# Two first streams on the raw operand, a softplus in three parts, and transfers moved to ScalarE's queue

### What is the reference?

```python
def rms_norm(x, g):
    xf = x.astype(jnp.float32)
    y = xf * lax.rsqrt(jnp.mean(xf * xf, axis=-1, keepdims=True) + EPS)
    return (y * g.astype(jnp.float32)).astype(x.dtype)

def compress(kv, pe, w1, w2):
    b, s, g, d = kv.shape
    ch = kv.reshape(b, s // CMP_STRIDE, CMP_STRIDE, g, d)
    nc = s // CMP_STRIDE - CMP_RATIO + 1
    blocks = jnp.concatenate([ch[:, r:nc + r] for r in range(CMP_RATIO)], axis=2)
    blocks = blocks + pe[None, None, :, None, :]
    hid = jax.nn.silu(jnp.einsum('bnlgd,lde->bnge', blocks, w1))
    return jnp.einsum('bnge,ef->bngf', hid, w2)

# first block, for each layer
h = rms_norm(x, norm_g[l])
proj = h @ w_in[l]
q, kv, g_logits, z_a, uv, z_b, merge_logits = jnp.split(proj, SPLIT_IDX, axis=-1)
o_a = nsa_attention(...) * jax.nn.silu(z_a)      # calls compress on k_c and v_c
o_b = spatial_gating(...) * jax.nn.silu(z_b)
merged = g_a * (o_a @ w_up_a[l]) + g_b * (o_b @ w_up_b[l])
x = x + merged @ w_out[l]
x = x + jax.nn.sigmoid(x @ w_ple_gate[l]) * (p[l] @ w_ple[l])

# second block: an even layer (SSD and convolution) and an odd one (neighbourhood attention)
dt = jax.nn.softplus(dt_raw.astype(jnp.float32) + bias.astype(jnp.float32))
log_a = dt * (-jnp.exp(a_log.astype(jnp.float32)))
u = val * jax.nn.sigmoid(gate)                   # conformer branch: product, then a convolution of 31 taps
```

### What does the change do?

The raw transpose of x, times the gain row, becomes the operand of the streams kvc and qa. Their sums are multiplied by the inverse root when VectorE moves them out of PSUM (before, ScalarE copied them). The normed operand is built beside these streams, for qb and what follows. ScalarE squares the second half of x after the splits of chunks 0 and 1, then issues the 13 parameter transfers (before: SyncE) and the 15 transfers of the compression weights (before: GpSimd), and then goes on with the splits of chunk 2. x is loaded by halves of its columns rather than its rows. The five semaphores of the compression become one counter. Softplus is cut in three, run at chunks 1, 2 and 3 of gg, and the convolution's parts move back by up to one chunk.

```diff
-FILL = 4
+FILL = 5
...
+        X_PARTS = [(tt, half) for half in range(2) for tt in range(2)]
...
-                for src, r, n in srcs:
-                    nc.sync.dma_start(PR[r:r + n, :], src).then_inc(S("params_landed"), 16)
...
-            load_stream(sp_eng, "kvc", between=load_params)
-            for n in ("qa", "qb", "kvs"):
+
+            for n in ("kvc", "qa", "qb", "kvs"):
...
-            load_w1(0)
-            load_w1(1)
             pool.wait_ge(S("pc_ready"), 4)
             side("qa")
 
-            pool.wait_ge(S("xT_copied"), 7)
+            pool.wait_ge(S("xT_copied"), 4)
+            pool.wait_ge(S("x_diag"), 4)
...
+            def x_split_hi(g_):
+                act.wait_ge(S("h1_psum"), g_ + 2)
+                for t in range(4 * g_, 4 * g_ + 4):
+                    nc.scalar.activation(MH[:, t, 0:S1], x_psum(g_)[:, t % 4, :], ACT.Copy, scale=GC[:, t:t + 1]).then_inc(S("xh_ready"), 1)
+
+            x_square(0)
+            x_square(1)
+            act.wait_ge(S("x_diag"), 1)
+            x_split_hi(0)
+            x_split_hi(1)
             split_hi(act, 0, 0)
+            x_split_hi(2)
+            split_hi(act, 0, 1)
+            x_split_hi(3)
+            split_hi(act, 1, 0)
+            split_hi(act, 1, 1)
+            x_square(2)
+            x_square(3)
+
+            def load_w1(j):
+                nm = "kv"[j]
+                landed = S(f"w1_landed_{nm}")
+                for half in range(2):
+                    o = slice(HD * half, HD * (half + 1))
+                    nc.scalar.dma_start(W1[j][o], A[f"cmp_w1_{nm}"][0].rearrange("(l b) d e -> b d l e", b=2)[half]).then_inc(landed, 16)
...
+                    for b in range(2):
+                        nc.scalar.dma_start(peT[o, j, b], A[f"cmp_pe_{nm}"][0].rearrange("(l b) d -> b d l", b=2)[b],
+                                            allow_slow_non_contiguous=True).then_inc(landed, 16)
+                for half in range(2 - j):
+                    nc.scalar.dma_start(W2[j][0:HD, HD * half:HD * (half + 1)], A[f"cmp_w2_{nm}"][0]).then_inc(landed, 16)
...
+                for src, r, n in srcs:
+                    nc.scalar.dma_start(PR[r:r + n, :], src).then_inc(S("params_landed"), 16)
...
+            load_params()
+            act.wait_ge(S("x_squared"), 4)
+            load_w1(0)
+            load_w1(1)
+
+            def x_root(i):
+                if i == 0:
+                    act.wait_ge(S("factor_ms"), 2)
+                    nc.scalar.activation(ms[:, 6:8], ms[:, 4:6], ACT.Sqrt).then_inc(S("factor_rt"), 2)
...
+            def h1_hi(g_):
                 act.wait_ge(src_ready, g_ + 1)
-                nc.scalar.activation(op(MH, S1)(g_), h1_psum(g_), ACT.Copy).then_inc(mh_ready, 1)
-                if g_ == 0:
-                    split_hi(act, 0, 1)
-                if g_ == 2:
-                    split_hi(act, 1, 0)
-            split_hi(act, 1, 1)
-
-            side("kvc", copy_to(qkvT[:, 8:12], ACT.Copy, S1))
-            side("qa", copy_to(qkvT[:, 0:4], ACT.Copy, S1, scale=HD ** -0.5))
+                act.wait_ge(half_done, 2 * ST["qa"].end - 2 if g_ < 2 else 2 * ST["qa"].end)
+                nc.scalar.activation(op(MH, S1)(g_), H1[g_], ACT.Copy).then_inc(mh_ready, 1)
+
+            def h1_early(i):
+                if i == 3:
+                    h1_hi(0)
+                    h1_hi(1)
+
+            side("kvc", extra=x_root)
+            side("qa", pre=h1_early)
+            h1_hi(2)
+            h1_hi(3)
+            act.wait_ge(acc_free, ST["qb"].p0)
             side("qb", copy_to(qkvT[:, 4:8], ACT.Copy, S1, scale=HD ** -0.5),
-                 extra=lambda i: silu_hidden(0) if i == 0 else None)
+                 extra=lambda i: silu_hidden(0) if i == 1 else None)
...
+            def x_split_lo(g_):
+                for t in range(4 * g_, 4 * g_ + 4):
+                    dve.wait_ge(S("xh_ready"), t // 2 * 2 + 2)
+                    V.scalar_tensor_tensor(out=ML[:, t, 0:S1], in0=x_psum(g_)[:, t % 4, :], scalar=GC[:, t:t + 1],
+                                           in1=MH[:, t, 0:S1].bitcast(F), op0=ALU.mult, op1=ALU.subtract).then_inc(S("xl_ready"), 1)
...
+            x_split_lo(0)
+            raw_copy(0)
+            x_split_lo(1)
+            x_split_lo(2)
+            x_split_lo(3)
+            raw_copy(1)
+            raw_copy(2)
+            raw_copy(3)
+            dve.wait_ge(S("x_squared"), 4)
...
+            def x_evac(base, scale):
+                def evac(j, par):
+                    V.scalar_tensor_tensor(out=qkvT[:, base + 2 * j:base + 2 * j + 2, :], in0=ps[:, pairof(par), 0:S1], scalar=scale,
+                                           in1=rstd[:, 0:S1].unsqueeze(1).to_broadcast([P, 2, S1]), op0=ALU.mult, op1=ALU.mult) \
+                        .then_inc(acc_free, 1)
+                return evac
...
+            side("kvc", x_evac(8, 1.0), extra=h1_first)
+            side("qa", x_evac(0, HD ** -0.5), pre=h1_rest, extra=raw_x)
+            h1_lo(2)
+            h1_lo(3)
...
             def softplus():
-                dve.wait_ge(S("sp_exp"), 2)
+                dve.wait_ge(S("sp_exp"), 3)
...
+            def softplus_series():
                 v.sync()
...
+            def softplus_end():
...
                     dt_bias()
                 if i == 1:
                     softplus()
-                for k in {2: (0,), 3: (1,), 4: (2, 3), 5: (4,), 6: (5, 6), 7: (7,), 8: (8, 9)}.get(i, (i + 1,) if 9 <= i < 14 else ()):
+                if i == 2:
+                    softplus_series()
+                if i == 3:
+                    softplus_end()
+                for k in {3: (0,), 4: (1, 2), 5: (3,), 6: (4, 5), 7: (6,), 8: (7, 8), 9: (9, 10)}.get(i, (i + 1,) if 10 <= i < 14 else ()):
                     if k % 4 == 0:
...
+            def multiply_x(c, n):
+                p = c // 2
+                o = ps[:, 2 * (p % 2) + n, 0:S1]
+                if p >= 2 and c % 2 == 0 and n == 0:
+                    pe.wait_ge(acc_free, p - 1)
+                if c == 0 and n == 0:
+                    pe.wait_ge(S("xT_copied"), 1)
+                if c == 2 and n == 0:
+                    pe.wait_ge(S("xT_copied"), 3)
+
+                def tile_wait(sem, t):
+                    if c < 2 and n == 0:
+                        pe.wait_ge(S(sem), t + 1)
+
+                pe.wait_ge(hi_ready, 2 * c + n + 1)
+                for k in range(8):
+                    t = 8 * (c % 2) + k
+                    tile_wait("xh_ready", t)
+                    T.matmul(o, hi8[c % 2][:, k, n * P:(n + 1) * P], MH[:, t, 0:S1], start=(c % 2 == 0 and k == 0), stop=False)
+                for k in range(8):
+                    t = 8 * (c % 2) + k
+                    tile_wait("xl_ready", t)
+                    T.matmul(o, hi8[c % 2][:, k, n * P:(n + 1) * P], ML[:, t, 0:S1], start=False, stop=False)
+                lo_wait(pe, c, n)
+                for k in range(8):
+                    mm = T.matmul(o, lo8[c % 2][:, k, n * P:(n + 1) * P], MH[:, 8 * (c % 2) + k, 0:S1], start=False,
+                                  stop=(c % 2 == 1 and k == 7))
+                mm.then_inc(half_done, 1)
...
-            for i in range(4):
-                stream_pe(pe, "kvc", need="h1", lo=i, hi=i + 1)
-                raw_x(i)
-            stream_pe(pe, "qa")
+            for c in range(ST["qa"].end):
+                for n in range(2):
+                    multiply_x(c, n)
+                if c == 2:
+                    rstd_rows()
+            raw_x(3)
+            stream_pe(pe, "qb", need="h1", hi=2)
             pe.wait_ge(S("pc_ready"), 4)
-            stream_pe(pe, "qb", hi=1)
             hidden(0)
-            stream_pe(pe, "qb", lo=1, hi=2)
+            stream_pe(pe, "qb", lo=2, hi=3)
             pe.wait_ge(S("hid_act"), 1)
```

More of the change, by code:

```diff
@@ L133 @@
 BUILT = {n: i + 1 for i, n in enumerate(["masks_ready", "tri_built", "ends_zeroed", "ends_clear", "vm_zeroed"])}
+CMP_PSUM = {n: i + 1 for i, n in enumerate(["kc", "sc", "vc", "gates", "pct"])}
 class Steps:
@@ L203, in build @@
         xnat = ar(14336, 2, D)
-        hnat = ar(0, 2, D)
+        sq_out = ar(2048, 4, 1024)
+        H1 = [ar(at, 4, S1) for at in (1024, 3072, 4096, 8640)]
         NGR = ar(18432, P)
@@ L529, in split_op_dve, with x_psum @@
             nc.vector.tensor_tensor(lo(g), src(g), hi(g).bitcast(F), ALU.subtract).then_inc(ml_ready, 1)
-        def h1_psum(g):
-            return ps[:, 2 * g:2 * g + 2, :].rearrange("p b (a n) -> p (b a) n", a=2)
+        X_BANK = (0, 4, 2, 6)
+        X_PARTS = [(tt, half) for half in range(2) for tt in range(2)]
+        def x_psum(g):
+            return ps[:, X_BANK[g]:X_BANK[g] + 2, :].rearrange("p b (a n) -> p (b a) n", a=2)
         def op(t, NT, n=4, tile0=0, off=0):
@@ L592, in _ @@
             nc.sync.dma_start(NGR[0:DT], A["norm_g"].rearrange("a (t n) -> (a t) n", t=DT)).then_inc(S("norm_g_landed"), 16)
-            for part in range(4):
```

(159 more changed lines are left out.)

1 line of the change is left out of this document (removed).

### What did one profiled run look like?

One profiled execution on the slowest core, in us unless ns is written; L12 is line 12 of the kernel. 1 busy time (PEld: TensorE's weight loads), 2 busy tenths in 40 slices (PEclk: granted clock), 3 DMA queues, 4 the chain that ended last, 5 costly groups with the idle time before them and its releaser, 6 DMA issues.

```text
span 2228.4 us, 42710 instructions
## 1 busy us (share of the span) xinstructions
PE 2191.6 (98%) x18291; PEld 2152.3 (97%) x18291; DVE 1506.5 (68%) x2603; ACT 1085.9 (49%) x1603; POOL 419.1 (19%) x349
## 2 busy tenths in 40 slices
PE   7999999999999999999999999999999999999998
PEld 7999999999999999989999989999999999999998
DVE  5555666664565567667999988769846447777564
ACT  4345555554544455344334566555545454444443
POOL 5110000000000000078788500471001011100000
PEclk9999999999999999999999999999999999999999
DMA  7865545656555665545555566566555555555662
GB/s 218 196 121 186 152 152 179 186 166 194 176 186 188 189 189 171 163 151 173 169 171 175 178 174 167 170 187 189 180 180 171 168 169 171 167 161 153 207 188 95
DMA packets 378791, 385.86 MB, mean 173 GB/s; under 512 B 14086, under 2 KB 371862, under 8 KB 378408
## 3 DMA queue, kind: packets, MB, share of 16 engines
q1 hardware_dynamic: 374394, 378.54, 55.9%
q0 software_dynamic: 2464, 3.21, 1.6%
q10 hardware_dynamic: 1744, 1.38, 0.2%
HBM read 380.72 MB, written 4.12 MB: 173 GB/s over the span
## 4 chain that ended last, share of the span: by engine, by line
PE 90%; DVE 5%; DMA 2%; ACT 1%; issue 1%; SPq 1%; POOL 0%; ACTq 0%; DVEq 0%
PE ps L480 28%; PE ps L490 27%; PE ps L485 27%; DMA raw<-in_w_in_dram 2%; DVE wlo L431 1%; PE ps L2668 1%; PE ps L2717 1%; ACT whi L424 1%; PE ps L2513 1%; PE ps L2484 0%; PE ps L2496 0%; PE ps L2737 0%; DVE op_lo L562 0%; DVE arena L2013 0%; DVE arena L2002 0%
## 5 line engine op out<-in xcount | busy, mean ns | idle before, releaser
L424 ACT ACTIVATE whi<-raw 128x1024 fp32r<-128x1024 f32 (+1 forms) x688 | 723.6, 1056 | 896.7 <-PE ps L490 860.3
L431 DVE TENSOR_TENSOR wlo<-raw,whi 128x1024 fp32r<-128x1024 f32 x550 | 670.6, 1228 | 461.9 <-ACT whi L424 460.8
L480 PE MATMUL ps<-op_hi,whi 128*128 128x256 f32 (+1 forms) x5440 | 787.6, 287 | 11.8 <-DVE arena L1832 5.5
L485 PE MATMUL ps<-op_lo,whi 128*128 128x256 f32 (+1 forms) x5440 | 773.4, 284 | 1.1 <-DVE op_lo L1766 0.6
L490 PE MATMUL ps<-op_hi,wlo 128*128 128x256 f32 (+1 forms) x5440 | 771.4, 284 | 0.4 <-POOL wlo L431 0.3
L480 PEld LDWEIGHTS ps<-op_hi,whi 128*128 128x128 f32 x5440 | 706.6, 189 | 21.5 <-issue 6.6
L485 PEld LDWEIGHTS ps<-op_lo,whi 128*128 128x128 f32 x5440 | 707.3, 189 | 1.7 <-DVE op_lo L1766 0.8
L490 PEld LDWEIGHTS ps<-op_hi,wlo 128*128 128x128 f32 x5440 | 705.7, 188 | 0.8 <-POOL wlo L431 0.5
L431 POOL TENSOR_TENSOR wlo<-raw,whi 128x1024 fp32r<-128x1024 f32 x134 | 323.6, 2419 | 1052.6 <-ACT whi L424 1052.3
L1895 DVE SCALAR_TENSOR_TENSOR ps<-arena,param_cols,ps 128x257 f32<-128x257 f32 (+6 forms) x448 | 183.4, 490 | 0.4
L884 POOL TENSOR_TENSOR arena<-arena,dt_nat 128x128 f32<-128x128 f32 x44 | 19.8, 480 | 193.4 <-DMA arena<-bias_by_column 193.4
(11 more groups left out here) (396 smaller groups left out, 1350.5 us busy)
## 6 DMA issues: line engine op xcount, KB each, us to landing
raw<-in_e_w_in_dram SPq DMA_DIRECT2D x96, 1024.0 KB, 5.4
raw<-in_w_in_dram SPq DMA_DIRECT2D x84, 1024.0 KB, 5.3
raw<-in_o_w_in_dram SPq DMA_DIRECT2D x64, 1024.0 KB, 5.8
raw<-in_e_w_out_dram SPq DMA_DIRECT2D x32, 1024.0 KB, 5.4
raw<-in_w_out_dram SPq DMA_DIRECT2D x16, 1024.0 KB, 5.3
raw<-in_w_ple_gate_dram SPq DMA_DIRECT2D x16, 1024.0 KB, 5.4
raw<-in_o_w_out_dram SPq DMA_DIRECT2D x16, 1024.0 KB, 5.3
arena<-cum_rows SPq DMA_DIRECT2D x16, 544.0 KB, 6.4
```

Source lines behind the costliest of these rows:

```text
L424: nc.scalar.activation(hi_view(c, n), half_view(raw[c % RING], c, n), ACT.Copy).then_inc(hi_ready, 1)
L431: own.tensor_tensor(lo_view(c, n), half_view(raw[c % RING], c, n), hi_view(c, n).bitcast(F), ALU.subtract).then_inc(lo_sem[kind], 1)
L480: nc.tensor.matmul(o, hi8[c % 2][:, k, n * P:(n + 1) * P], MH[:, t, off:off + NT], start=(i % cpp == 0 and k == 0 and not (joint and n)), ...
L485: nc.tensor.matmul(o, hi8[c % 2][:, k, n * P:(n + 1) * P], ML[:, t, off:off + NT], start=False, stop=False, skip_group_check=joint)
```

### How long did it take before?

| measure | value |
|---|---|
| median of 3 runs | 2227.95 us (2227.87 to 2228.74) |
| the profiled execution's own time | 2230.12 us |
| its span | 2228.4 us |
| PE, PEld busy | 98%, 97% |
| DVE, ACT, POOL busy | 68%, 49%, 19% |
| granted TensorE clock, mean | 0.995 |
| 18.27 to 34.36 us: PE busy, granted clock | 14.19 of 16.09 us, 0.79 |
| 34.36 to 80 us: PE busy, granted clock | 44.03 of 45.64 us, 1.00 |
| transfers from 20 to 27.5 us | 28 packets, 0.20 MB, 27 GB/s |

### What happened to the run time?

Slower: a run takes 0.95% more time than it did.

The changed kernel takes 2250.39 us (median of 4 runs, 2249.27 to 2252.57), the kernel before 2228.34 us beside it (2227.87 to 2229.06). The ratio is 1.0095, 95% interval 1.0083 to 1.0107: about 22 us slower. The profiled executions have spans of 2249.3 and 2228.4 us, 20.9 us apart.

A forecast was written before the change was run, and what follows sets the result against it. The kernel was taken as bound by TensorE nearly everywhere, so time moves only where TensorE waits. Sum: 2228 + 14 (late chunk 2) + 1.5 (clock) - 5.5 (softplus) = 2238 us, range 2220 to 2252.

The forecast's parts named there:

- ScalarE is held by the issue of its own transfers: At the start, ScalarE issues 13 parameter and 15 compression transfers before splitting chunk 2; the first compression transfers stop it about 14 us.
- ScalarE free near 49 us, chunk 2 at 50: At the start: 22 + 4 + 14 = 40 us, then a dozen finely cut issues; chunk 2 at about 50, not 35.65, loss 14 us.
- 1.5 us for a clock that falls: At the start, TensorE's clock falls in the pause before chunk 2, costing about 1.5 us more.
- Nothing between chunk 2 and the stage of dt, where the softplus stands: Time moves only where TensorE waits; the change touches two such places, the start and the dt stage, so no term between.
- Softplus, minus 5.5 us: At the dt stage, cutting the softplus puts the first gate pair's product ahead of series and end; TensorE's 5.5 us wait goes.
- The start on the raw operand would alone be worth about 8 us: At the start, first products on raw transposes begin about 13.8 us, two chunks done near 27; alone worth about 8 us.

### Why was the prediction right in direction and too small?

The prediction had the kernel slower, at 2238 us; it took 2250.39, so the loss was 22 us and not 10. The main cause is the place of the compression weights. Their 15 transfers, issued by ScalarE behind the parameters, hold its sequencer until 55.39 us, and TensorE stands still for 30.1 us before chunk 2, the third 1 MB chunk of the weights (they count from 0). With these transfers alone on GpSimd's queue again, TensorE's wait for chunk 2 was gone, one of 11.5 us for chunk 4 came in its place, and the kernel took 2235.14 us: 15.3 of the 22 us.

- **ScalarE is held by the issue of its own transfers.** Right. ScalarE sat idle for 33.2 us, released by nothing but its own sequencer. The wall that the parameters made on SyncE's queue (13.9 us for one issue) stood on ScalarE's too: 18.3 us. With the weights put ahead of the parameters the same pair issued in 3.9 us and the kernel took 2242.21 us. On this mechanism the Trainium skill ("DMA: Bandwidth & Descriptors", section "Issuing engines are not separate DMA queues") says that issuing takes sequencer time that is usually small beside the transfer. The parameters took about 0.3 us each to issue; two transfers of 4 KB behind them took 18.3 us, which is not small, and the measurement decides.
- **ScalarE free near 49 us, chunk 2 at 50.** This is the term that failed, by its size. The prediction added up 22 us, 4 for the parameters, 14 for the stop behind them and 9 for the finely cut transfers. ScalarE was free at 55.4 us, and chunk 2 began at 56.6. The 4 us were not spent: the parameters had been issued from 16.3 to 20.6 us, beside ScalarE's own operations, and the weights' transfers began at 22.2. But the stop was 18.3 us and not 14, and the finely cut transfers took 14 us behind it (20.3 us for all 15 when nothing stood in front of them) and not 9. The loss there was 20.9 us, not 14.
- **1.5 us for a clock that falls.** It was 2.4 us: after the pause of 30.1 us the first 24 products of chunk 2 ran at about half speed, at a granted clock of 0.50.
- **Nothing between chunk 2 and the stage of dt, where the softplus stands.** This failed too: a term of 5.3 us was missing. The change builds the key blocks, the operand of the compression, on VectorE just before they are used, where the kernel before had them 4.1 us ahead. TensorE waits 3.8 us for them, and the 32 products behind the wait take 1.5 us more than before. The wait is there in all three kernels with the raw start that were tried beside the change, wherever the transfers stood. That it goes when the blocks are built earlier was not tried.
- **Softplus, minus 5.5 us.** TensorE's wait for the first gating product behind the softplus went as said (5.5 to 0.4 us). So did 1.9 us of slow products behind the wait, which the prediction had left out: 42 in 7 us at a granted clock of 0.73, where 58 go at 1.00. In the kernel before, with this part of the change alone, 2221.41 us against 2228.38: 7.0 us.
- **The start on the raw operand would alone be worth about 8 us.** Wrong by omission. TensorE did start at 14.4 us and was through with two chunks at 26.5, but the gain needs chunk 2 to be there. With both groups of transfers in their old places chunk 2 landed as late as before, TensorE waited 9.7 us for it, and the kernel took 2229.61 us: as long as before (interval of the ratio 0.9995 to 1.0014), though the shorter softplus is in it. So this start, with its key blocks, costs 8 us as it stands, and the trace shows it directly: TensorE reaches the first key-score products 8.2 us later than in the kernel before.
- **What was not in the sum: the parameters slow the weights' transfers from another queue.** With only the parameters on ScalarE's queue the kernel took 2235.14 us, with them back on SyncE's 2229.61: 5.5 us. The size is rough, as the runs of the two kernels overlap and their intervals touch; in the traces TensorE reaches the first key-score products 3.3 us apart. The mechanism is clearer. The 1 MB transfer of chunk 4 took 24.4 and 29.3 us to land with the parameters under way on ScalarE's queue, and 7.9 us in a kernel that issued them only after 42 us. That agrees with the Trainium skill ("DMA: Bandwidth & Descriptors", section "Issuing engines are not separate DMA queues"), by which transfers from all issuing engines run on the same 16 DMA engines.

The whole 22 us split into 15.3 for the weights' place, 5.5 for the parameters' place and about 8 for the raw start with its later key blocks, less 7.0 for the softplus. Each of these is the difference of two neighbours in one row of kernels, so that they add up is no proof, and another order of the steps could share them out otherwise. The traces give a second account, at a step that all these kernels share: at the first key-score products the changed kernel is 28.6 us behind the kernel before, of which 17.1 belong to the weights' place, 3.3 to the parameters' and 8.2 to the raw start.

What stays open: why an issue stops (the traces show the stop, not its reason), and why the finely cut transfers stop a second time, for 6.3 us, with no parameters ahead. A weight chunk from SyncE's queue was under way when that stop began; that it is the reason was not tried. Nor was the kernel with the compression weights on ScalarE's queue and only the parameters back on SyncE's. How much of the 15.3 us needs both groups on one queue is known only from the changed order on it, which saved 8.2 us.

### What carries over to other kernels?

A transfer's issue can stop the engine that issues it. Before one is moved to a computing engine's queue, look at how long the issues behind the same neighbours took on the queue that they leave, and at what that engine does next. Look also at small rows that are under way: here a 1 MB transfer from another queue took 24 to 29 us to land beside them, and 7.9 without them. And a wait of TensorE cost more than its length here: the 5.5 us pause cost 7.0 and the 30.1 us pause 2.4 on top, in slow products behind it.

### What was not expected of the hardware?

- The 13 parameter transfers move 536 KB in rows of up to 8 KB. In the kernel before, between 20 and 27.5 us, while SyncE stood in an issue for 13.9 us, 28 packets moved at 27 GB/s and kept 6.4% of the 16 DMA engines busy, which is one engine's time:

```profile
DMA packets 28, 0.20 MB, mean 27 GB/s; under 512 B 1, under 2 KB 4, under 8 KB 4
q1 hardware_dynamic: 28, 0.20, 6.4%
```

The trace doesn't name the transfer that they belong to, but 24 of the 28 are of 8 KB or more, the length of a parameter row. The Trainium skill ("DMA: Bandwidth & Descriptors", section "Why a DMA increments its semaphore by 16 and not by 1") has the number of engines of a transfer follow from divisors of its slowest dimension. For the largest of the 13, with 31 rows, that makes one engine, which agrees with the 6.4%.

- A transfer of 4 KB in single elements cost ScalarE's sequencer 0.8 us at best (1.66 us for two) and up to 18.3 us for two; GpSimd issued the same ones at 0.82 to 0.86 us each in the kernel before, from 48 us on.
